# The second layer's experts on 64 sorted rows, unsplit fp32 on two column halves of TensorE, fed by whole weight slabs

## What was changed

The first layer's experts keep their code. The second layer's get code of their own: each expert takes 64 sorted rows instead of 128, and weights and rows stay plain fp32. Gate and up products go to partitions 0 to 63 and 64 to 127 of one bank, and so do the two 512-wide halves of the down product. Weights come as whole 2 MB slabs in six places, three of them in the arena, the others in actT, rows and half of the ring. Two stores of 64 x 512 an expert take the place of one of 128 x 1024. The pass for long lists is entered above 64 rows in the second layer. Apart from the experts, the input rows are loaded ahead of the first modulation weights, the evictions and roundings of the normed rows are in another order, and the first two projection groups of each layer are run together, chunk by chunk.

The diff, with the removed code of the experts (it stays as the branch for the first layer) left out:

```diff
+        SHORT = 64
+        xT_s = arena[:, 0:KD * (4 * P + SHORT)].rearrange("p (k n) -> p k n", k=KD)
+        xe_s = [arena[:, 4608 + D * t:4608 + D * t + D] for t in range(4)]
+        flat = ring[:].rearrange("p a b -> p (a b)")
+        xc = flat[:, SLAB:SLAB + 1024].rearrange("p (b k s) -> p b k s", b=2, k=KD)
+        acT = flat[:, SLAB + 1024:SLAB + 1536].rearrange("p (b k s) -> p b k s", b=2, k=KF)
+        sgl_s, act_s = flat[:, SLAB + 2048:SLAB + 2560], flat[:, SLAB + 2560:SLAB + 3072]
+        y_s = flat[:, SLAB + 3072:SLAB + 4096].rearrange("p (b n) -> p b n", b=2)
+        whole = ([arena[:, 9216 + SLAB * i:9216 + SLAB * i + SLAB] for i in range(3)]
+                 + [actT[:].rearrange("p a b -> p (a b)"), rows[:].rearrange("p a b -> p (a b)"), flat[:, 0:SLAB]])
+        SLABS = [(0, 0), (0, 1)]
+        for e_ in range(NE):
+            SLABS += [(e_ + 1, 0), (e_ + 1, 1)] if e_ + 1 < NE else []
+            SLABS += [(e_, 2)]
+        STORED = 16 * (NE + 1)
...
-        LONG_FROM = P
+        LONG_FROM = [P, SHORT]
...
-            return eng.If(n_max > LONG_FROM)
+            return eng.If(n_max > LONG_FROM[l])
...
+            sp.dma_start(x_sb[:], T["rows_in"].rearrange("p (i d) -> p i d", i=NT)).then_inc(S["x_in"], 16)
             for s in range(4):
-                if s == 2:
-                    sp.dma_start(x_sb[:], T["rows_in"].rearrange("p (i d) -> p i d", i=NT)).then_inc(S["x_in"], 16)
...
+                    def whole_loaded(i):
+
+                        e, m = SLABS[i]
+                        src = wts_e[m][e].rearrange("(p k) n -> p (k n)", k=KF if m == 2 else KD)
+                        sp.dma_start(whole[i % 6], src).then_inc(ml[i % 6], 16)
+
+                    sp.wait_ge(S["omix"], NT + tiles_of(1))
+                    for i in range(3):
+                        whole_loaded(i)
+                    slabs(RING_LOOP[1])
+                    sp.wait_ge(S["lpt"], NT + tiles_of(1))
+                    whole_loaded(3)
+                    sp.wait_ge(S["scat"], 16 * 2 * (NT + tiles_of(1)))
+                    for t in range(4):
+                        sp.dma_start(xe_s[t], X_s[t * P:(t + 1) * P, :]).then_inc(es[t], 16)
+                    whole_loaded(4)
+                    sp.wait_ge(S["slab_used"], RING_LOOP[1])
+                    for i in range(5, len(SLABS)):
+                        if i >= 6:
+                            e, m = SLABS[i - 6]
+                            sp.wait_ge(S["c_dn" if m == 2 else "c_gu"], e + 1)
+                        whole_loaded(i)
+                    sp.wait_ge(S["c_dn"], NE)
+                    sp.wait_ge(S["ystore"], STORED + 32 * NE)
...
+                    for e in range(NE):
+                        E.next("y_a")
+                        E.next("y_d")
+                        at = pool.value_load(offs[0:1, e:e + 1], min_val=0, max_val=2 * TT)
+                        pool.dma_start(Y_s[bass.ds(at, P), :], y_e).then_inc(S["ystore"], 16)
+
+                    E.wait("ystore", 16 * (NE * (l + 1) + 1))
+                else:
+                    for e in range(NE):
+                        pool.wait_ge(S["y_a"], NE + e + 1)
+                        at = pool.value_load(offs[0:1, e:e + 1], min_val=0, max_val=4 * P)
+                        if e:
+                            pool.wait_ge(S["ystore"], STORED + 32 * e)
+                        for h in range(2):
+                            pool.dma_start(Y_s[bass.ds(at, SHORT), 512 * h:512 * h + 512],
+                                           y_s[64 * h:64 * h + 64, e % 2, :]).then_inc(S["ystore"], 16)
+                    pool.wait_ge(S["ystore"], STORED + 32 * NE)
...
+                    if q == 0:
+                        pair = [group(), group()]
+                        E.wait("xt_v", 4 * l + 1)
+                        for ki, k in enumerate(CHUNKS):
+                            h = k < 4
+                            if ki % 4 == 0:
+                                E.wait("in_rest", 10 * l + h + 1)
+                            E.next("h_round")
+                            for b, (c, j) in zip(pair, jobs):
+                                x = h_hi[:, k, j * P:(j + 1) * P]
+                                mm(b, x, in_hi(l, h)[:, k % 4, :], start=(ki == 0), stop=False)
+                                mm(b, x, in_half(l, h, in_lo)[:, k % 4, :], start=False, stop=False)
+                        for b, (c, j) in zip(pair, jobs):
+                            for ki, k in enumerate(CHUNKS):
+                                if b is pair[0]:
+                                    E.next("h_rest")
+                                last = mm(b, h_lo[:, k, j * P:(j + 1) * P], in_hi(l, k < 4)[:, k % 4, :], start=False, stop=(ki == KD - 1))
+                                if ki == 3 and (c, j) == jobs[-1]:
+                                    last.then_inc(S["in_used"], 1)
+                            last.then_inc(S["proj"], 1)
+                            gi += 1
+                        if len(jobs) == 2:
+                            pe.wait_ge(S["proj"], E.n["proj"])
+                            pe.sem_inc(S["slab_used"], 1)
+                        jobs = jobs[2:]
...
+                    def rows_turned(t):
+
+                        pe.wait_ge(es[t], 32)
+                        if t == 1:
+                            pe.wait_ge(S["mod_ev"], NMOD * L)
+                        if t >= 2:
+                            pe.wait_ge(S["x_tile"], sorted_tiles(0) + t - 1)
+                        for k in range(KD):
+                            last = tr(ps[4 + 2 * (t % 2) + k // 4][:, (k % 4) * P:(k % 4 + 1) * P], xe_s[t][:, k::KD], ident[:])
+                        last.then_inc(S["xtr"], 1)
+
+                    def landed(e, m):
+
+                        i = SLABS.index((e, m))
+                        pe.wait_ge(ml[i % 6], 16 * (NE + i // 6 + 1))
+                        return whole[i % 6].rearrange("p (k n) -> p k n", k=KF if m == 2 else KD)
+
+                    def gate_up(e):
+
+                        pe.wait_ge(S["x_rest"], NE + e + 1)
                         if e >= 2:
+                            pe.wait_ge(S["a_d"], NE + e - 1)
+                        w = [landed(e, m) for m in range(2)]
+                        for k in range(KD):
+                            for m in range(2):
+                                last = mm(ps[e % 2][64 * m:64 * m + 64, :], xc[:, e % 2, k, :], w[m][:, k, :], start=(k == 0), stop=(k == KD - 1))
+                        last.then_inc(S["c_gu"], 1)
+
+                    def act_turned(e):
+
+                        pe.wait_ge(S["a_d"], NE + e + 1)
+                        if e >= 2:
+                            pe.wait_ge(S["a_rest"], NE + e - 1)
+                        for k in range(KF):
+                            last = tr(ps[2 + e % 2][:, 64 * k:64 * k + 64], act_s[0:64, k::KF], ident[0:64, 0:64])
+                        last.then_inc(S["atr"], 1)
+
+                    def down(e):
+
+                        pe.wait_ge(S["a_rest"], NE + e + 1)
+                        if e >= 2:
+                            pe.wait_ge(S["y_a"], NE + e - 1)
+                        w = landed(e, 2)
+                        for k in range(KF):
+                            for h in range(2):
+                                last = mm(ps[4 + e % 2][64 * h:64 * h + 64, :], acT[:, e % 2, k, :], w[:, k, 512 * h:512 * h + 512],
+                                          start=(k == 0), stop=(k == KF - 1))
+                        last.then_inc(S["c_dn"], 1)
+                    for t in range(4):
+                        rows_turned(t)
+                    pe.wait_ge(S["x_tile"], sorted_tiles(0) + 4)
+                    gate_up(0)
+                    for e in range(NE):
+                        if e + 1 < NE:
+                            gate_up(e + 1)
+                        act_turned(e)
+                        down(e)
+                    pe.wait_ge(S["y_a"], 2 * NE)
...
+                h_evicted(4)
+                h_evicted(6)
+                E.wait("xt", 2 * l + 2)
+                h_rounded(4)
+                h_rounded(5)
+                h_evicted(2)
+                h_rounded(6)
+                h_rounded(7)
+                if l == 0:
+                    in_rounded(0, 1)
+                h_evicted(0)
+                for k in (2, 3, 0, 1):
+                    h_rounded(k)
...
+                    def rows_kept(t):
+
+                        act.wait_ge(S["xtr"], sorted_tiles(0) + t + 1)
+                        for h in range(2):
+                            last = copy(xT_s[:, 4 * h:4 * h + 4, t * P:(t + 1) * P], ps[4 + 2 * (t % 2) + h].rearrange("p (k s) -> p k s", k=4))
+                        E.step(last, "x_tile")
+
+                    def gate_silu(e):
+
+                        act.wait_ge(S["c_gu"], e + 1)
+                        if e:
+                            act.wait_ge(S["a_d"], NE + e)
```

(160 more changed lines are left out.)

311 lines of the change are left out of this document (183 added, 128 removed).

## The program it belongs to

```python
def grouped_moe(h, router_w, router_b, wg, wu, wd):
    ...
    y = jnp.zeros((N, h.shape[1]), jnp.float32)
    for e in range(N_EXPERTS):
        a = jax.nn.silu(h @ wg[e]) * (h @ wu[e])
        y = y + combine[:, e:e + 1] * (a @ wd[e]).astype(jnp.float32)
    return y.astype(h.dtype)
```

## The kernel as it stood

| | us |
|---|---|
| time, median of 3 runs | 1370.77 (1367.22 to 1377.81) |
| the profiled execution's own time | 1368.54 |
| its span, first to last instruction | 1366.9 |
| TensorE busy, matmuls | 1176.6 (86%) |
| VectorE busy | 921.9 (67%) |
| ScalarE busy | 705.8 (52%) |
| GpSimd busy | 182.1 (13%) |
| products of the experts, both layers (L956) | 806.1, 2304 records |
| rounding of the weights on ScalarE, both layers | 367.7, 192 instructions |
| remainders of the weights on VectorE, both layers | 431.7, 192 instructions |

### Profiler output for the unedited kernel

The page is one execution under the profiler, slowest core; times in us unless marked ns, Lnnn a source line. Parts: engine busy times, 40 slices in busy tenths (PEclk is TensorE's granted clock), DMA queues, the critical chain, the costliest instruction groups (busy, mean ns, idle before and its releaser), DMA issues.

```text
span 1366.9 us, 16012 instructions
## 1 busy us (share of the span) xinstructions
PE 1176.6 (86%) x6086; PEld 895.0 (65%) x6086; DVE 921.9 (67%) x985; ACT 705.8 (52%) x776; POOL 182.1 (13%) x170
## 2 busy tenths in 40 slices
PE   6699979879987999999997597787985999999992
PEld 4488835564466788887777486544555788877771
DVE  1436286872264899999992736578445899998982
ACT  2433256620132888787772432355032878877760
POOL 0001160620002000000002010445002000000001
PEclk9799989999997999999998798899997999999996
DMA  9331335314255999999985031535634999999982
GB/s 378 126 124 62 129 133 185 124 62 185 76 233 190 356 416 403 376 395 386 384 339 201 30 124 62 200 124 185 249 121 151 350 383 394 393 382 382 371 315 108
DMA packets 47359, 327.60 MB, mean 240 GB/s; under 512 B 5280, under 2 KB 7584, under 8 KB 17328
## 3 DMA queue, kind: packets, MB, share of 16 engines
q1 hardware_dynamic: 39184, 297.15, 56.6%
q0 software_dynamic: 8096, 29.40, 5.5%
HBM read 300.28 MB, written 26.25 MB: 239 GB/s over the span
## 4 chain that ended last, share of the span: by engine, by line
PE 26%; DVE 17%; DMA 14%; issue 7%; ACT 5%; POOL 2%; DVEq 0%; ACTq 0%; POOLq 0%; PEldq 0%; SPq 0%
PE banks L956 17%; DMA arena<-in_moe_w_down 9%; DVE w_lo L1682 4%; DVE arena L1330 3%; PE banks L866 2%; DVE xs L1688 2%; PE banks L716 2%; DMA ring<-in_w_in 1%; ACT xs L1027 1%; DMA arena<-in_moe_w_up 1%; ACT w_hi L1027 1%; POOL expert_in L561 1%; PE banks L714 1%; DVE arena L1525 1%; ACT acs L1027 1%
## 5 line engine op out<-in xcount | busy, mean ns | idle before, releaser
L1682 DVE TENSOR_TENSOR w_lo<-arena,w_hi 128x2048 fp32r<-128x2048 f32 x192 | 431.7, 2284 | 31.4 <-ACT w_hi L1027 30.9
L1027 ACT ACTIVATE w_hi<-arena 128x2048 fp32r<-128x2048 f32 x192 | 367.7, 1918 | 136.6 <-DMA arena<-in_moe_w_down 43.5
L956 PE MATMUL banks<-w_hi,xs 128*128 128x512 f32 x1024 | 330.5, 393 | 0.6 <-DVE xs L1688 0.6
L956 PEld LDWEIGHTS banks<-w_hi,xs 128*128 128x128 f32 x1024 | 192.7, 188 | 39.8 <-DVE xs L1688 0.8
L956 PE MATMUL banks<-w_lo,xs 128*128 128x512 f32 x512 | 199.6, 390 | 0.0
L956 PE MATMUL banks<-w_hi,acs 128*128 128x512 f32 x512 | 174.4, 405 | 12.1 <-DVE w_lo L1682 6.9
L1027 ACT ACTIVATE arena<-banks 128x512 f32<-128x512 f32 (+3 forms) x108 | 60.2, 570 | 143.8 <-PE banks L716 32.4
L956 PEld LDWEIGHTS banks<-w_hi,acs 128*128 128x128 f32 x512 | 98.1, 192 | 47.6 <-DVE w_lo L1682 17.2
L956 PEld LDWEIGHTS banks<-w_lo,xs 128*128 128x128 f32 x512 | 96.3, 188 | 18.9
L956 PE MATMUL banks<-w_lo,acs 128*128 128x512 f32 x256 | 101.6, 397 | 0.0
L568 POOL DMA_DIRECT2D expert_out<-ring x32 | 17.2, 537 | 594.7 <-issue 594.7
(11 more groups left out here) (196 smaller groups left out, 1815.0 us busy)
## 6 DMA issues: line engine op xcount, KB each, us to landing
arena<-in_moe_w_gate SPq DMA_DIRECT2D x64, 1024.0 KB, 7.7
arena<-in_moe_w_up SPq DMA_DIRECT2D x64, 1024.0 KB, 8.4
arena<-in_moe_w_down SPq DMA_DIRECT2D x64, 1024.0 KB, 7.0
ring<-in_w_mod SPq DMA_DIRECT2D x20, 2048.0 KB, 8.0
ring<-in_w_in SPq DMA_DIRECT2D x8, 2048.0 KB, 7.3
expert_out<-ring POOLq DMA_DIRECT2D x32, 512.0 KB, 8.8
arena<-in_w_mod SPq DMA_DIRECT2D x4, 2048.0 KB, 17.0
ring<-in_w_out SPq DMA_DIRECT2D x4, 2048.0 KB, 8.2
```

The source lines that it names most:

```text
L956: last = mm(bank, act2[:, a, ka, :], w[b][:, k, 512 * h:512 * h + 512], start=(ka == 0 and a + b == 0), stop=(ka == kk - 1 and a == 1))
L1027: return A(o, i, ACT.Copy)
L1682: v.tensor_tensor(w_lo[:, i % 6], raw[:, i % 6, :], w_hi[:, i % 4].bitcast(f32), ALU.subtract).then_inc(S["w_rest"], 1)
```

## Measured

New time over old: 0.951, so faster.

| | before | after |
|---|---|---|
| time, median, us | 1370.85 | 1302.69 (1299.31 to 1308.16, 4 runs) |
| ratio to before, 95% interval | | 0.951 (0.948 to 0.955) |
| span of the profiled execution, us | 1366.9 | 1297.6 |

The account below looks back on a forecast made before the run. The weight stream was taken to bound the second layer's experts: from 1061 us, 239 us at 386 GB/s, then the tail, put the last store at 1305 instead of 1342.9 us, some 38 us less; predicted 1331 us, between 1312 and 1349.

Parts of the forecast that it names:

- Step 1: Second layer's experts: full DMA queues taken as a weight-stream limit, 88 MB weights plus 4.2 MB stores taking 239 us at 386 GB/s.
- Step 2: Second layer's expert products: two column halves side by side take about 10.8 us an expert, below the stream's 17.0 us.
- Step 3: Second layer's experts: stores 0.52 to 0.26 MB each, stream from about 1061 us, last store 1305 instead of 1342.9 us.
- Step 4: Reordered first projections, outside the experts: effect put within 4 us.
- The rival: Second layer's long-list branch streams all 100 MB again, at least 260 us, about 1590 us or more; slower overall: chance 0.11.
- the rival of halves that run one after the other: Second layer's expert products: column halves don't overlap, giving about 1400 us; no chance of its own given.

## Afterwards

### Why the prediction missed its range

It gave 1331 us, 1312 to 1349, and the kernel took 1302.7 us. The direction was right, but the gain of 68 us was 1.7 times the forecast 40 us.

**The main cause.** TensorE limited the second layer's experts before: 72 split products of 0.227 us and 4 transposes make 16.8 us an expert, and the pace was 17.6 us in the profiled execution (17.2 us in one with the same expert code). From 1080 to 1240 us it waited 1.7 us for others; in the kernel after, 32 us, 27 of them for loads. With the remainder's products alone left out of the old kernel it took 1347 us instead of 1368; with VectorE's remainders left out as well it took 1347 us too. The change brings an expert's work on TensorE to 12.0 us, the weight stream becomes the limit, and the stream runs at 427 GB/s: 6.55 MB, 15.3 us an expert. That holds only because gate and up share the array. With the two one after the other, all else as changed, the kernel took 1367.3 us, as much as before. Of the 69 us between the two profiled spans, 35 us are gained from the first to the 14th expert's store, 14 us in the last two experts, 7 us between the scatter of the rows and the first store, and 12.5 us ahead of the scatter.

**Step 1: the stage is bound by its weight stream, at 386 GB/s.** This failed, and it carried most of the error. The prediction read the full DMA share as a stream at its limit. But 0.26 MB less to store for each expert left the old kernel's time where it was (ratio 0.999, 0.995 to 1.003) and lowered the rate to 380 GB/s, while the share still read 1.00. 386 GB/s was the demand of TensorE. With the products with the remainder left out, the same loads and stores ran at 409 GB/s. The old kernel's own trace had shown more than 386 GB/s, too: in the first layer's experts, with the same six places and 128-row stores, the rate was 416 GB/s where two tiles of rows were loaded besides, TensorE being busy without a gap:

```profile
478.40:512.60 34.20, 34.20 (x164) 28.70 (x163) 31.23 (x21) 27.73 (x23) 1.09 (x2) 1.00 1.01 416
```

(The last three numbers are the granted clock, the DMA share and GB/s.) The changed kernel shows 427 GB/s, and 429 with an additional 128-row store for each expert. The 92.3 MB of the prediction's sum (88.1 of weights, 4.2 of stores) take 216 us at 427 GB/s and 239 us at 386: 23 of the 28 us of the miss.

The Trainium skill, page "DMA: Bandwidth & Descriptors", section "Where 436 GB/s comes from", gives 435 GB/s as the ceiling of the 16 DMA ports on the state buffer's side. The traces agree, with 420 to 429 GB/s in the long windows in which the loads were the limit.

**Step 2: two column halves run side by side, so TensorE leaves the path.** Right. Forecast were 10.8 us an expert for the products; measured were 7.1 + 3.7 us at full clock, and 12.0 us with the transposes and the copy between. With gate and up on the same columns the product took 13.7 us. The Trainium skill, page "TensorEngine Tiling (Array Packing)", section "Key Properties", says that tiles operate independently and can load weights and multiply in parallel; the trace agrees, with two products started 0.04 us apart.

**Step 3: fewer store bytes, an earlier start and a shorter tail.** Right in kind. Bytes are worth what they weigh: 8.4 MB more of stores cost 18 us, so the 4.2 MB saved are worth about 9 us once the stream is the limit, though nothing in the old kernel. The first slab came free at 1047.5 us, where the prediction had 1061 us. The tail was undersized: both last down products stand in it, and the last load landed at about 1264 us, some 10 us ahead of the last store, against the 5 us forecast.

**Step 4: the reordered first projections, within 4 us.** Too small. These parts alone gave 11 us (ratio 0.992, 0.989 to 0.995). In the profile 6.5 to 7.2 us are there by the first layer's first projections, with the input rows loaded first and two groups run together; the prediction read no rows of that stretch. No run separates the load order from the order of the products.

**A gain that no step named.** The two first scatters of sorted rows fell from 2.46 and 2.48 us to 1.11 and 0.97 us, and the rows landed 2.8 us earlier after the first began. They ran beside VectorE's weight remainders before. With these remainders cut to 16 columns in the old kernel, the first two scatters took 1.11 and 0.96 us.

**The rival** of an expert with over 64 rows did not come about: the pass for long lists ran in no execution. Nor did the rival of halves that run one after the other: it was put at about 1400 us, and with gate and up alone made to run so, the kernel took 1367.3 us.

Summed against the forecast for the last store, 1305 us: the first slab free 13.5 us earlier (the parts outside the experts and the scatters brought the rows forward, and executions of one kernel differ by some of it), the stream 22 us shorter (217 instead of 239 us) and 5 us more of tail make about 1275 us; measured 1274.6 us.

What stays open: of the old kernel's 17.2 to 17.6 us an expert, TensorE explains the step to 16.6 us and the store bytes, by estimate, 0.6 us. The last 0.7 us to 15.3 us, the step from 404 or 409 GB/s to 427, may come from places of 2 MB instead of 1 MB, or from the missing rounding between landing and use; no run took these apart. The waits point at the second, without settling it: in the old kernel without the products with the remainder, TensorE waited 28 of 160 us for VectorE's remainders and split activations, and with the weights' remainders left out as well, 32.5 of 160 us for the split activations. The size of the transfers is not it, as loads of 1 MB into the 2 MB places ran at 420 GB/s. Nor is it shown why the old kernel's rate dipped behind its stores, to about 290 GB/s from the first to the fifth microsecond. The same store in the changed kernel brings no dips, so it is not the store alone. With VectorE busy only a quarter of the time the old kernel still dipped to about 310 GB/s behind four of nine stores, so it is not VectorE's remainders alone either.

### What to carry to other kernels

A DMA share of 1.00 doesn't say that the transfers are the limit: here it read full at 380 GB/s as at 429, while a load of 1 MB took 7 to 8.4 us from issue to landing. Compare the rate with the best that the kernel itself shows, and count the other engines' work for each unit of the loop beside it; where two come within a few per cent of each other, take bytes off one and see which way the time goes.

Few rows (64 here) make it worth putting two plain fp32 products on two column halves instead of splitting them into three fp32r products: 12.0 against 16.8 us of TensorE for an expert, and no rounding on two other engines.

### What the runs showed of the hardware

- The DMA share is no measure of the bytes moved. Over 160 us it was 1.00 at 380, 389 and 404 GB/s, and 1.01 at 409 to 429; it fell, to 0.86, only in the kernel with gate and up one after the other, at 351 GB/s. In one microsecond of the kernel before it read 1.05 at 254 GB/s.
- At full clock a product of plain fp32 on 64 columns, with 512 moving, shows as two records 0.43 us apart, and one on the other half of the columns runs beside it, started 0.04 us later: 32 records in 7.1 us against 13.7 us on one half.
- A scatter's issue on GpSimd takes 0.95 to 1.11 us alone and 2.45 to 2.48 us beside a VectorE instruction with two inputs in the state buffer. Both kinds stand in the same old code: with remainders of 16 columns the first two took 1.11 and 0.96 us, and with full remainders 2.45 and 2.48 us. The timeline of GpSimd in the kernel before, and then in the same kernel with the remainders cut to 16 columns (start, us, instruction):

```profile
1030.75 2.46 POOL L561 DMA_INDIRECT expert_in<-rows,idx  x1 [24.16 <-DVE offs L1675]
1033.51 2.48 POOL L561 DMA_INDIRECT expert_in<-rows,idx  x1 [0.30 <-issue]
1036.29 0.95 POOL L561 DMA_INDIRECT expert_in<-rows,idx  x1 [0.30 <-issue]
```

```profile
1033.14 1.11 POOL L561 DMA_INDIRECT expert_in<-rows,idx  x1 [24.16 <-DVE offs L1675]
1034.56 0.96 POOL L561 DMA_INDIRECT expert_in<-rows,idx  x1 [0.30 <-issue]
```

  The Trainium skill, page "GPSIMD Engine Reference", section "1. Specifications", says that GpSimd's way to the state buffer is shared with VectorE, with contention from VectorE instructions that have two inputs there. The runs agree, with 2.46 against 1.11 us.
- With TensorE busy 65 of 80 us in pieces, the mean granted clock was 0.95 of full, but it is a mean of two levels. Every second expert waited 3.4 us for a load, and then the clock was at 1.2 instead of 2.4 GHz for about 3.3 us, so that its gate and up product took 8.8 us. After the shorter waits of 1.7 us the product ran at full clock, in 7.1 us. Two microseconds of such an expert, at the lower level and then at the higher one:

```profile
1150.00:1151.00 1.00, 1.00 (x6) 0.45 (x4) 0.00 (x0) 0.00 (x0) 0.00 (x0) 0.50 0.96 406
...
1152.00:1153.00 1.00, 1.00 (x6) 0.35 (x4) 0.00 (x0) 0.00 (x0) 0.00 (x0) 1.00 0.97 410
```
